# Expert weights packed by pairs on the host: two transfers of long rows in place of six

## The chip, the cores and the metric

The kernel runs on one core of a Trainium2 chip (trn2). The metric is device time in microseconds (us), the median of several runs; host work before the launch, such as arranging the arrays, is not in it.

## The reference

The program takes 1024 tokens of width 1024 through two blocks, all in float32. The first block is a latent attention mixer with a gated side input. The second is a mixer of two recurrences (a gated delta rule and a retention), then a hierarchical mixture of experts: a router picks one of 8 groups for each token and the best 2 of the 8 experts in it, so 2048 rows of work are spread over 64 experts. Only this last part is touched:

```python
gate = lax.ragged_dot(xs, w_gate, group_sizes)   # xs: the 2048 rows, sorted by expert
up = lax.ragged_dot(xs, w_up, group_sizes)       # w_gate, w_up: (64, 1024, 256)
y = lax.ragged_dot((silu(gate) * up), w_down, group_sizes)   # w_down: (64, 256, 1024)
out = jnp.zeros_like(ht).at[tok].add(y * weights[order][:, None])
```

Every expert's three matrices are 1 MB each, so 192 MB of weights are read once.

## The kernel before, in words

The stages run one behind the other, each engine with its own list of instructions: the attention block, then the projections and the two recurrences of the second block, then the expert stage (`moe_sp`, `moe_pe`, `moe_act`, `moe_dve`, `moe_pool`, lines 2872 to 3256), then the final sum and norm (`f_sp` and the others, from line 3274).

The expert stage goes over 32 pairs of experts, `N_FIX` = 32. A pair is worked on in 128 rows: 64 slots for either expert, about half of them filled; empty slots carry an index out of bounds, which the gather and the scatter skip. (Pairs beyond 32, for experts with more than their slots, are handled by loops in `more_pairs` that depend on the data; in the profiled execution their bodies do not run.) For a pair p:

- POOL gathers the pair's token rows from DRAM by an indirect DMA (line 3202) into one of `NB` = 2 buffers `rows`.
- PE turns the rows (`turn_rows`, line 2901), ACT and DVE copy them out with the norm's gain (lines 2975, 2977), PE multiplies them with the gate and up weights (`gate_up`, 32 matmuls, line 2912), ACT and DVE form silu(gate) times up (lines 2998, 3007), PE turns that (line 2921) and multiplies it with the down weights (`down`, 16 matmuls, line 2931), ACT and DVE copy the result out (line 3016).
- POOL scatters the result rows to DRAM by an indirect DMA (line 3207), from one of two buffers `y_out`.

PE's order in step p is: products of pair p, turning of the rows of pair p + 1, down products of pair p - 1, turning of the activations of pair p (`moe_pe`, lines 2950 to 2956). POOL's order is: gather of pair p + 2, scatter of pair p - 1 (lines 3225 to 3231); the scatter waits for the copies of the result, so the gather of the pair after stands behind it. ACT also squares each gathered row for its norm (line 2986).

The weights have `NG` = 4 buffers of a pair's gate and up matrices (32 KB per partition each) and 2 buffers of a pair's down matrices (16 KB per partition). SP issues their loads (`load_gu`, line 2846, and `load_d`, line 2850): a transfer for each matrix, in which a partition's share is one contiguous row of 8 KB. Pairs 0 and 1 (gate, up and down) and the gate and up weights of pairs 2 and 3 are loaded while the recurrences end (`d_sp`, before line 2150), where the stores of the token rows `x_d` go through the same queue. From pair 4 on, `moe_sp` waits until PE has finished the products of pair p - 4 before it issues the load of pair p, and until PE has finished the down products of the pair two before, for the down weights. PE waits for all four gate and up transfers of a pair on one semaphore (64, line 2940) and for both down transfers (32, line 2944). Between stages without work PE runs idle turns (line 160).

DMA engines: 16, each of which serves 8 partitions of a transfer over 128 partitions. SP's transfers go through one queue (q1 in the views), POOL's through another (q0).

Of the kernel before, what the change touches and what calls it, by code (L numbers as in the profile page):

```python
# [15 lines left out]
P = 128  # L16
# [14 lines left out]
EXPERTS, GROUPS, PER_GROUP, DE = 64, 8, 8, 256  # L31
# [71 lines left out]
def build(nc, A, out):  # L103

    ctx = ExitStack()
    with ctx:  # L106
        def sem(name):
            return ctx.enter_context(nc.semaphore(name))
# [3 lines left out]
        def sb(name, shape, off, dt=F32):  # L112
            return nc.alloc_sbuf_tensor_at(name, shape, dt, offset=base_off + off)
# [8 lines left out]
        def wait(eng, semaphore, value):  # L122

            if not isinstance(value, int):
                eng.wait_ge(semaphore, value)
                if eng.engine in (mybir.EngineType.Pool, mybir.EngineType.SP):
                    eng.sem_inc(s_alone, 1)
            elif value > 0:  # L130
                eng.wait_ge(semaphore, value)
# [1737 lines left out]
        NG, NB = 4, 2  # L1869
# [231 lines left out]
        def d_sp(sp):  # L2101
            for s in range(T + 3):
# [17 lines left out]
                if s == T:  # L2120
                    copied(sp, f"U{LEV - 1}", T - 1)
                    full(sp, "ST", T - 2)
                    dve_o.wait(sp, "mixed", T - 2)
                    load_gu(sp, 0)
                if s == T + 1:
                    dve_o.wait(sp, "mixed", T - 1)
                    copied(sp, "SR", T - 1)
                    full(sp, "ST", T - 1)
                    load_gu(sp, 1)
                    for p in range(2):  # L2130
                        load_d(sp, p)
                t = s - 2
                if 0 <= t < T:
                    copied(sp, "OUT0", t)
                    copied(sp, "OUT1", t)
                    sp.dma_start(x4_d[t * P:(t + 1) * P, :], res2[t % 2][:, :]).then_inc(s_x4st[t % 2], 16)
            full(sp, "OUT1", T - 1)
            load_gu(sp, 2)
            full(sp, "H1", T - 1)
            act_l.wait(sp, "sq", T - 1)  # L2140
# [668 lines left out]
        w_gu = [sb(f"w_gu{q}", [P, 2, 2, KD, DE], W_GU_AT[q]) for q in range(NG)]  # L2809
        w_d = [sb(f"w_d{q}", [P, 2, 2, D], W_D_AT[q]) for q in range(NB)]  # L2810
# [20 lines left out]
        s_load = [sem(f"w_gu_in{q}") for q in range(NG)]  # L2831
        s_loadd = [sem(f"w_d_in{q}") for q in range(NB)]
# [4 lines left out]
        s_xm = s_more = sem("more_tables_ready_then_more_pairs_done")  # L2837
        USES_G, USES = len(range(0, N_FIX, NG)), [len(range(q, N_FIX, NB)) for q in range(NB)]

        def expert_rows(w, e):  # L2840
            return A[w][0].rearrange("e (p k) n -> e p (k n)", p=P)[e]

        def load_gu(sp, p):
            for h in range(2):
                for i, w in enumerate(("w_gate_2", "w_up_2")):
                    sp.dma_start(w_gu[p % NG][:, h, i, :, :].rearrange("p k n -> p (k n)"), expert_rows(w, 2 * p + h)).then_inc(s_load[p % NG], 16)

        def load_d(sp, p):
            for h in range(2):
                sp.dma_start(w_d[p % NB][:, h, :, :].rearrange("p k n -> p (k n)"), expert_rows("w_down_2", 2 * p + h)).then_inc(s_loadd[p % NB], 16)  # L2850

        def m_free(eng, b, n):

# [6 lines left out]
        def more_pairs(eng, body, after=lambda n: None):  # L2860

            wait(eng, s_xm, 1)
            n = eng.value_load(more_i[0:1, 0:1], min_val=0, max_val=N_MORE)  # L2865
            with eng.If(n > 0):  # L2866
                with eng.Fori(0, N_MORE) as i:
                    with eng.If(i < n):
                        body(i)
                after(n)  # L2870
# [24 lines left out]
        def turn_rows(pe, n, q):  # L2895

            by_k = rows[q][:, :].rearrange("q (p k) -> q k p", k=KD)
            for j in range(2):
                m_free(pe, j, n)
                for k in range(4):  # L2900
                    mm = pe.transpose(ps[:, j, k * P:(k + 1) * P], by_k[:, 4 * j + k, :], ident)
                mm.then_inc(bank_full[j], 1)

        def gate_up(pe, n, q):

            for j in range(2):
                m_free(pe, j, n + 1)
            m_free(pe, 2, n)
            for k in range(KD):
                for h in range(2):  # L2910
                    half = slice(HB * h, HB * h + HB)
                    mm = pe.matmul(ps[half, 2, :].rearrange("p (g n) -> p g n", g=2), rows_t[:, k, half], w_gu[q][:, h, :, k, :],  # L2912
                                   start=(k == 0), stop=(k == KD - 1))
            mm.then_inc(bank_full[2], 1)

        def turn_act(pe, n):
            wait(pe, s_acts, n + 1)
            m_free(pe, 3, n)
            by_k = act_g[:, :].rearrange("q (p k) -> q k p", k=2)
            for k in range(2):  # L2920
                mm = pe.transpose(ps[:, 3, k * P:(k + 1) * P], by_k[:, k, :], ident)
            mm.then_inc(bank_full[3], 1)

        def down(pe, n, q):
            m_free(pe, 3, n + 1)
            for j in range(2):
                m_free(pe, 4 + j, n)
                for k in range(2):
                    for h in range(2):
                        half = slice(HB * h, HB * h + HB)  # L2930
                        mm = pe.matmul(ps[half, 4 + j, :], act_tt[:, k, half], w_d[q][:, h, k, j * BANK:(j + 1) * BANK], start=(k == 0), stop=(k == 1))  # L2931
                mm.then_inc(bank_full[4 + j], 1)

        def moe_pe(pe):
            def turn(p):
                pe.wait_ge(s_gath[p % NB], 16 * (p // NB + 1))
                turn_rows(pe, p, p % NB)

            def products(p):
                pe.wait_ge(s_load[p % NG], 64 * (p // NG + 1))  # L2940
                gate_up(pe, p, p % NG)

            def results(p):
                pe.wait_ge(s_loadd[p % NB], 32 * (p // NB + 1))
                down(pe, p, p % NB)
            turn(0)
            products(0)
            turn(1)
            turn_act(pe, 0)
            for p in range(1, N_FIX):  # L2950
                products(p)
                if p + 1 < N_FIX:
                    turn(p + 1)
                results(p - 1)
                turn_act(pe, p)
                more_pe(pe, p)
            results(N_FIX - 1)

            def body(i):
                wait(pe, s_gath[0], 16 * i + 16 * (USES[0] + 1))  # L2960
                turn_rows(pe, i + N_FIX, 0)
                wait(pe, s_load[0], 64 * i + 64 * (USES_G + 1))
                gate_up(pe, i + N_FIX, 0)
                turn_act(pe, i + N_FIX)
                wait(pe, s_loadd[0], 32 * i + 32 * (USES[0] + 1))
                down(pe, i + N_FIX, 0)
            more_pairs(pe, body)

        def half_rows(eng, n):
# [473 lines left out]
```

## Time and profile before

| | |
|---|---|
| Device time, median of 3 runs | 2100.64 us (2099.01 to 2103.1) |
| Profiled execution, first to last instruction (span) | 2099.1 us |
| Time of the profiled execution beside its span | not listed; the median stands 1.5 us above the span |
| PE, DVE, ACT, POOL busy over the span | 93%, 37%, 32%, 30% |
| Mean granted TensorE clock | 0.973 of full speed |
| Moved by DMA over the span | 367.14 MB in 101622 packets |

How to read it: the shares are means over stages of very different kinds. The expert stage is the last quarter of the span, from about 1557 us (first gathered rows turned) to about 2050 us (last down product); the final sum and norm take the rest. Views by stretch of time show that stage alone.

### The profile page before, as it was taken

What the parts mean: (1) busy time and instruction counts of PE and PEld (TensorE: products, weight loads), DVE (VectorE), ACT (ScalarE), POOL (GpSimd) and SP (SyncE); (2) the same over time, 40 slices, a digit from 0 to 9 for tenths busy, and PEclk for the clock granted to TensorE, in tenths of its full rate; (3) what the DMA queues carried; (4) which work ended last, traced back from release to release, by engine and by line L of the source; (5) the groups of instructions that cost most, each with busy time, mean ns of one, the idle gap of its engine ahead of it and who ended that gap; (6) DMA issues with size and microseconds to landing.
All of it is one profiled execution on the core that took longest, in us unless ns stands there. A gap on an engine that the chain in (4) does not pass through costs nothing. (4 is left out here: it accounts for less than half of the span.)

```text
span 2099.1 us, 31435 instructions
## 1 busy us (share of the span) xinstructions
PE 1942.7 (93%) x12039; PEld 1376.1 (66%) x12039; DVE 781.3 (37%) x1439; ACT 669.6 (32%) x1484; POOL 621.0 (30%) x674
## 2 busy tenths in 40 slices
PE   8999999999999989999999999999979888888885
PEld 7998887877787766888888766777653233333332
DVE  5233246666553442441113356656531111111114
ACT  5333145555323442332122243333213222222221
POOL 1235378242120110001003666666212112121111
PEclk9999999999999999999999999999999899998998
DMA  5103461211311144631432422121389999999997
GB/s 210 53 32 129 140 215 35 51 26 46 141 71 40 43 108 76 84 72 66 111 120 86 143 89 94 62 72 47 140 346 417 424 425 424 414 425 425 425 369 301
DMA packets 101622, 367.14 MB, mean 175 GB/s; under 512 B 18470, under 2 KB 41195, under 8 KB 74603
## 3 DMA queue, kind: packets, MB, share of 16 engines
q1 hardware_dynamic: 83632, 323.06, 42.5%
q0 software_dynamic: 16704, 42.10, 5.1%
q8 instruction: 98, 1.61, 0.3%
q14 instruction: 42, 0.34, 0.0%
q10 hardware_dynamic: 1146, 0.04, 0.0%
HBM read 320.98 MB, written 60.95 MB: 182 GB/s over the span
## 5 line engine op out<-in xcount | busy, mean ns | idle before, releaser
L2912 PE MATMUL ps<-w_gu,rows_t 128*64 128x512 f32 x1024 | 242.7, 629 | 28.2 <-DMA w_gu<-w_up 26.3
L2912 PEld LDWEIGHTS ps<-w_gu,rows_t 128*64 128x64 f32 x1024 | 75.0, 144 | 171.4 <-issue 142.4
L2931 PE MATMUL ps<-w_d,act_tt 128*64 128x512 f32 x512 | 127.5, 644 | 25.9 <-DMA w_d<-w_down 25.8
L3207 POOL DMA_INDIRECT y_d<-y_out,asg_i x32 | 32.4, 1013 | 378.2 <-DVE y_out L3016 378.2
L2352 PE MATMUL ps<-w_o,mix_t 128*128 128x512 f32 x256 | 123.0, 609 | 0.0
L3007 DVE SCALAR_TENSOR_TENSOR act_g<-ps,rs_c,act_g 128x256 f32<-128x256 f32 x32 | 15.5, 484 | 286.5 <-ACT act_g L2998 286.5
L1125 ACT ACTIVATE prob<-ps,stats 128x1024 f32<-128x1024 f32 (+7 forms) x128 | 94.5, 738 | 62.1 <-DVE stats L1088 61.7
L315 PE MATMUL ps<-tk_lo,h_hi 128*128 128x512 f32 x256 | 100.4, 392 | 3.0 <-DVE tk_lo L307 3.0
L315 PE MATMUL ps<-tk_hi,h_lo 128*128 128x512 f32 x256 | 100.3, 392 | 0.0
L315 PE MATMUL ps<-tk_hi,h_hi 128*128 128x512 f32 x256 | 100.2, 391 | 0.0
L1088 DVE TENSOR_REDUCE stats<-ps 128x1 f32<-128x1024 f32 (+7 forms) x128 | 97.0, 758 | 4.4
L487 PE MATMUL ps<-w_u_lo,x_hi 128*128 128x444 f32 (+2 forms) x256 | 93.0, 363 | 5.7 <-DVE x_lo L307 3.7
L2931 PEld LDWEIGHTS ps<-w_d,act_tt 128*64 128x64 f32 x512 | 36.5, 147 | 93.5 <-issue 63.1
L1003 PE MATMUL ps<-consts,prob 128*128 128x128 f32 x576 | 89.3, 277 | 6.8 <-DVE prob_t L1062 5.4
L487 PE MATMUL ps<-w_u_hi,x_lo 128*128 128x444 f32 (+2 forms) x256 | 92.0, 359 | 0.0
L487 PE MATMUL ps<-w_u_hi,x_hi 128*128 128x444 f32 (+2 forms) x256 | 91.8, 359 | 0.0
L834 POOL TENSOR_SCALAR stats<-stats 128x1 f32<-128x1 f32 (+1 forms) x40 | 8.3, 208 | 278.2 <-ACT junk_b L1397 102.7
L2998 ACT ACTIVATE act_g<-ps,rs_c 128x256 f32<-128x256 f32 x32 | 15.2, 474 | 232.8 <-PE ps L2912 232.8
L315 PE MATMUL ps<-h_lo,ch_hi 128*128 128x512 f32 x192 | 76.8, 400 | 8.9 <-DVE ch_lo L307 5.6
L1003 PEld LDWEIGHTS ps<-consts,prob 128*128 128x128 f32 x576 | 65.8, 140 | 19.9 <-ACT prob L1125 9.1
L1018 PE MATMUL ps<-prob_t,v_all 128*64 128x128 f32 x1152 | 77.0, 278 | 0.9 <-DVE prob_t L1062 0.9
L315 PE MATMUL ps<-k_lo,q_hi 96*128 96x512 f32 (+2 forms) x192 | 76.7, 400 | 1.1 <-ACTq L1129 1.1
(486 smaller groups left out, 4467.9 us busy)
## 6 DMA issues: line engine op xcount, KB each, us to landing
w_gu<-w_gate SPq DMA_DIRECT2D x64, 1024.0 KB, 19.4
w_gu<-w_up SPq DMA_DIRECT2D x64, 1024.0 KB, 22.5
w_d<-w_down SPq DMA_DIRECT2D x64, 1024.0 KB, 19.6
w_tk<-w_in SPq DMA_DIRECT2D x5, 2048.0 KB, 12.3
proj_d<-tok_o POOLq DMA_DIRECT2D x40, 256.0 KB, 2.3
tk_in<-proj_d SPq DMA_DIRECT2D x8, 1280.0 KB, 5.9
w_ch<-w_in SPq DMA_DIRECT2D x12, 512.0 KB, 10.4
proj_d<-conv_o POOLq DMA_DIRECT2D x12, 512.0 KB, 3.9
```

The source lines that it names most:

```text
L315: mm = pe.matmul(out_, a, b_, start=(n == 0), stop=(n == 3 * len(pairs) - 1))
L487: mm = pe.matmul(b[:, 0:U_COLS[g][1]], a[:, k, :], w[:, k, :], start=(n == 0), stop=(n == 3 * KD - 1))
L1003: mm = pe.transpose(b[:, (k - 4 * g) * P:(k - 4 * g + 1) * P], prob[j % 2][:, k * P:(k + 1) * P], ident)
L1018: mm = pe.matmul(ps[half, b, (i % 4) * P:(i % 4 + 1) * P], v_all[:, k, bass.ds(u * (2 * VD) + a * VD, VD)], prob_t[(2 * x + a) % 4][:, k, ...
L1088: v.tensor_reduce(nmax[j % 4], flat[:, 0:n], AX.X, ALU.max, negate=True).then_inc(s_max, 1)
L1125: act.activation(prob[j % 2][:, 0:n], flat[:, 0:n], ACT.Exp, bias=nmax[j % 4], accum_out=rsum[p][:, row(j), j % 2:j % 2 + 1]).then_inc(s_e ...
L2352: mm = pe.matmul(b, mix_t[:, k, :], w_o2[:, k, j * BANK:(j + 1) * BANK], start=(k == 0), stop=(k == KD - 1))
L2912: mm = pe.matmul(ps[half, 2, :].rearrange("p (g n) -> p g n", g=2), rows_t[:, k, half], w_gu[q][:, h, :, k, :], start=(k == 0), stop=(k == ...
L2931: mm = pe.matmul(ps[half, 4 + j, :], act_tt[:, k, half], w_d[q][:, h, k, j * BANK:(j + 1) * BANK], start=(k == 0), stop=(k == 1))
L2998: act.activation(act_g[:, :], ps[:, 2, 0:DE], ACT.Silu, scale=scale_of(c)).then_inc(s_actg, 1)
L3007: v.scalar_tensor_tensor(act_g[:, :], ps[:, 2, DE:], scale_of(c), act_g[:, :], ALU.mult, ALU.mult).then_inc(s_acts, 1)
L3207: pool.indirect_dma_start(out=y_d, out_offset=bass.IndirectOffsetOnAxis(ap=idx, axis=0), in_=y_out[q][:, :], in_offset=None, bounds_check= ...
```

## The change

The host makes two more arrays. In `pairs_gu` a pair of experts has 128 rows, one per partition, in which the partition's gate and up rows of both experts follow one another: 32 KB. In `pairs_d` the same is done for the down matrices: 16 KB. `load_gu` becomes one transfer of 4 MB in place of four of 1 MB, `load_d` one of 2 MB in place of two. The buffers in SBUF and what lies in them stay the same. PE's waits count 16 per pair in place of 64 and 32. The old arrays are still passed, for the loop bodies beyond 32 pairs, whose waits are set to the new counts. SP's order and its waits stay the same.

```diff
         def load_gu(sp, p):
-            for h in range(2):
-                for i, w in enumerate(("w_gate_2", "w_up_2")):
-                    sp.dma_start(w_gu[p % NG][:, h, i, :, :].rearrange("p k n -> p (k n)"), expert_rows(w, 2 * p + h)).then_inc(s_load[p % NG], 16)
+            sp.dma_start(w_gu[p % NG][:, :, :, :, :].rearrange("p h i k n -> p (h i k n)"), A["pairs_gu"][p]).then_inc(s_load[p % NG], 16)
 
         def load_d(sp, p):
-            for h in range(2):
-                sp.dma_start(w_d[p % NB][:, h, :, :].rearrange("p k n -> p (k n)"), expert_rows("w_down_2", 2 * p + h)).then_inc(s_loadd[p % NB], 16)
+            sp.dma_start(w_d[p % NB][:, :, :, :].rearrange("p h k n -> p (h k n)"), A["pairs_d"][p]).then_inc(s_loadd[p % NB], 16)
...
             def products(p):
-                pe.wait_ge(s_load[p % NG], 64 * (p // NG + 1))
+                pe.wait_ge(s_load[p % NG], 16 * (p // NG + 1))
                 gate_up(pe, p, p % NG)
 
             def results(p):
-                pe.wait_ge(s_loadd[p % NB], 32 * (p // NB + 1))
+                pe.wait_ge(s_loadd[p % NB], 16 * (p // NB + 1))
                 down(pe, p, p % NB)
...
-                wait(pe, s_load[0], 64 * i + 64 * (USES_G + 1))
+                wait(pe, s_load[0], 64 * i + (16 * USES_G + 64))
...
-                wait(pe, s_loadd[0], 32 * i + 32 * (USES[0] + 1))
+                wait(pe, s_loadd[0], 32 * i + (16 * USES[0] + 32))
...
+    by_pair = lambda w: arrays[w].reshape(EXPERTS // 2, 2, P, -1).transpose(0, 2, 1, 3)
+    arrays["pairs_gu"] = np.ascontiguousarray(np.stack([by_pair("w_gate_2"), by_pair("w_up_2")], axis=3).reshape(EXPERTS // 2, P, -1))
+    arrays["pairs_d"] = np.ascontiguousarray(by_pair("w_down_2").reshape(EXPERTS // 2, P, -1))
```

## Rows read from the trace of the kernel before

**Rows 1.** Busy time by stretch: PE, PEld, DVE, ACT, POOL, clock, DMA share, GB/s.

```profile
1600.00:1800.00 200.00, 173.47 (x790) 64.86 (x788) 35.07 (x86) 48.82 (x120) 39.97 (x54) 0.94 1.01 424
1800.00:2000.00 200.00, 168.49 (x746) 62.44 (x742) 27.45 (x58) 45.72 (x114) 35.17 (x48) 0.93 1.01 422
...
2020.00:2036.00 16.00, 15.77 (x66) 5.51 (x64) 1.87 (x3) 3.64 (x9) 0.57 (x1) 0.84 0.65 259
```

**Rows 2.** Waits of PE, 1500 to 2060 us: us in total, times, longest.

```profile
PE ps L2912 <- DMA w_gu<-w_up: 26.3, 12, 4.1
PE ps L2931 <- DMA w_d<-w_down: 25.8, 10, 5.5
...
PE ps L2901 <- DMA rows<-x_d,src_i: 5.1, 1, 5.1
```

**Rows 3.** Waits of SP, 1500 to 2060 us.

```profile
SPq L2850 <- PE ps L2931: 223.4, 30, 18.4
```

**Rows 4.** SP's issues in order of time: start, us, instruction.

```profile
1569.27 0.33 SPq L2846 DMA_DIRECT2D w_gu<-w_gate  x1
...
1580.25 0.33 SPq L2846 DMA_DIRECT2D w_gu<-w_gate  x1
```

**Rows 5.** PE in order of time, products of the last pair.

```profile
2034.41 7.09 PE L2912 MATMUL ps<-w_gu,rows_t 128*64 128x512 f32 x32 [0.23 <-DMA w_gu<-w_up]
```

**Rows 6.** DMA queues, 292 to 298 us: packets, MB, share of 16 engines.

```profile
q1 hardware_dynamic: 622, 2.55, 103.0%
```

**Rows 7.** DMA queues, 1520 to 1534 us, weights alone.

```profile
DMA packets 821, 5.94 MB, mean 424 GB/s; under 512 B 96, under 2 KB 96, under 8 KB 96
...
q1 hardware_dynamic: 821, 5.94, 100.5%
```

**Rows 8.** DMA queues, 1726 to 1732 us, a scatter and a gather beside weights.

```profile
q1 hardware_dynamic: 271, 1.99, 78.5%
q0 software_dynamic: 259, 0.55, 23.5%
```

**Rows 9.** DMA queues, 1720 to 2000 us.

```profile
q1 hardware_dynamic: 14897, 108.48, 91.9%
q0 software_dynamic: 5184, 9.67, 8.9%
```

**Rows 10.** The first gather and the first turning, in order of time.

```profile
1548.52 1.18 POOL L3202 DMA_INDIRECT rows<-x_d,src_i  x1 [7.27 <-DVE src_i L2671]
...
1557.24 1.97 PE L2901 MATMUL ps<-consts,rows 128*128 128x128 f32 x8 [5.14 <-DMA rows<-x_d,src_i]
```

**Rows 11.** DMA queues, 1552.8 to 1559.4 us, and (second row) 1562 to 1570 us.

```profile
q1 hardware_dynamic: 310, 2.27, 81.3%
...
q1 hardware_dynamic: 6, 0.03, 1.0%
```

**Rows 12.** DMA issues: count, KB each, us to landing; the last: 1562 to 1570 us.

```profile
w_gu<-w_gate SPq DMA_DIRECT2D x64, 1024.0 KB, 19.4
...
rows<-x_d,src_i POOLq DMA_INDIRECT x32, 9.3
...
w_gu<-w_gate SPq DMA_DIRECT2D x1, 1024.0 KB, 4.7
```

**Rows 13.** POOL's first scatter and next gather; PE's turnings of pairs 3 and 4.

```profile
1586.51 1.01 POOL L3207 DMA_INDIRECT y_d<-y_out,asg_i  x1 [10.52 <-DVE y_out L3016]
...
1588.68 1.12 POOL L3202 DMA_INDIRECT rows<-x_d,src_i  x1 [0.21 <-issue]
...
1592.27 1.15 PE L2901 MATMUL ps<-consts,rows 128*128 128x128 f32 x8
...
1604.39 1.15 PE L2901 MATMUL ps<-consts,rows 128*128 128x128 f32 x8
```

**Rows 14.** DMA queues, 1392 to 1395 us, rows of 10 KB.

```profile
q1 hardware_dynamic: 104, 1.06, 89.2%
```

More of the change, by code:

```diff
@@ L2838, in build @@
         USES_G, USES = len(range(0, N_FIX, NG)), [len(range(q, N_FIX, NB)) for q in range(NB)]
-        def expert_rows(w, e):
-            return A[w][0].rearrange("e (p k) n -> e p (k n)", p=P)[e]
         def load_gu(sp, p):
-            for h in range(2):
-                for i, w in enumerate(("w_gate_2", "w_up_2")):
-                    sp.dma_start(w_gu[p % NG][:, h, i, :, :].rearrange("p k n -> p (k n)"), expert_rows(w, 2 * p + h)).then_inc(s_load[p % NG], 16)
+            sp.dma_start(w_gu[p % NG][:, :, :, :, :].rearrange("p h i k n -> p (h i k n)"), A["pairs_gu"][p]).then_inc(s_load[p % NG], 16)
         def load_d(sp, p):
-            for h in range(2):
-                sp.dma_start(w_d[p % NB][:, h, :, :].rearrange("p k n -> p (k n)"), expert_rows("w_down_2", 2 * p + h)).then_inc(s_loadd[p % NB], 16)
+            sp.dma_start(w_d[p % NB][:, :, :, :].rearrange("p h k n -> p (h k n)"), A["pairs_d"][p]).then_inc(s_loadd[p % NB], 16)
         def m_free(eng, b, n):
```

## The prediction

> **What bounds the kernel now.** I read the busy times by stretch first, because the change touches only the loads of the expert weights. From 1600 to 2000 us the DMA engines are busy all the time (share 1.01) and move 422 to 424 GB/s, while PE is busy for 168 to 173 of 200 us [rows 1]. So the expert stage runs at the pace of the DMA engines. The waits agree: PE stands 26.3 us for gate and up weights and 25.8 us for down weights, and for gathered rows 5.1 us once, before the first pair [rows 2]. SP, which issues the loads, mostly waits for PE to free a buffer, 223.4 us at the down loads alone [rows 3], so the issuing is not the limit.
>
> The saturated stretch begins when SP issues the loads of pair 5 at 1580.25 us (pair 4's went out at 1569.27 onto an empty queue) [rows 4] and ends when pair 31's gate and up weights land: PE starts on them at 2034.41, after a wait of 0.23 us [rows 5]. The share falls to 0.65 after 2020 us [rows 1]. What comes behind follows PE and is untouched. The end therefore moves with two things: when the stretch starts (PE's first pair sets that) and how long the engines need for its bytes.
>
> **What a piece costs.** Two pure stretches give the price of a packet. In 6 us 622 pieces of 4 KB passed at 103.0% of 16 engines: 6 × 16 × 1.030 / 622 = 159 ns each as recorded, and the records overlap by 3.0%, about 4.5 ns [rows 6]. In 14 us 725 pieces of 8 KB and 96 semaphore packets passed at 100.5% [rows 7]. With the small ones at 9 ns (an estimate: the constant found here), a piece takes (14 × 16 × 1.005 − 0.9) / 725 = 309 ns. The 4096 bytes between the two cost 150 ns, so 27.3 bytes per ns and engine, and 159 − 150 = 9 ns are left as a constant per piece, of which the overlap hides about 4.5. On this line 32 KB take some 1209 ns and 16 KB some 607 ns.
>
> **The change, part by part.**
> Fewer pieces. Each engine serves 8 of the 128 partitions. For a pair it now moves 32 pieces and 4 semaphore packets (gate, up) and 16 and 2 (down); after, 8 and 1, and 8 and 1. That is 32 pieces and 4 semaphore packets fewer: 32 × 4.5 + 4 × 6 = 0.17 us a pair (0.13 and 0.04). In the saturated stretch lie 27 gate and up loads and 30 down loads: 27 × 0.13 + 30 × 0.04 = 4.7 us. With nothing hidden (9 ns each) it is 32 × 9 + 4 × 9 = 0.32 us a pair, 9 us in all; if the constant is not per piece, 0. I take 4.7, since the overlap stands in the same row as the duration.
>
> Fewer issues. Four of six DMA instructions of SP go, at 0.33 us or a little more each [rows 4]. SP's waits for PE hide them; without that cover they would be some 1.3 us a pair. The new semaphore steps (16 for 64 and for 32) cost nothing: PE waited for all transfers of a buffer already. The packing is done on the host, outside the time.
>
> The first gather. The DMA engines serve POOL's queue (gathers, scatters) and SP's in turn, one packet each: in 6 us where both were busy, SP's queue passed 271 packets and POOL's 259 [rows 8]. Over 280 us POOL's had 5184 and SP's 14897 [rows 9]. A pair has 16 × 54 = 864 of SP's, so these are 17.2 pairs, 16.24 us each; and 5184 over the 18 scatters and 18 gathers issued there is 288 = 16 × 18, nine packets per engine for each, about half of them full rows. The gather of pair 0 is issued at 1548.52, and PE starts on it at 1557.24 [rows 10], while the weights of pairs 2 and 3 still come in: from 1552.8 to 1559.4 SP's queue moved 2.27 MB, after 1562 only 6 packets [rows 11]. With 309 ns between them the nine packets need 9 × 0.31 + 4 × 0.16 = 3.5 us. With 1209 ns they would need 11.6, but after some five such pieces (2.27 MB are 4.3 per engine) the weights are through and the rest runs free, so the gather lands about 6 us after its first packet: 2.5 us later (1.5 if the weights end earlier, 4 if a full piece stands ahead of it). PE idles there already, and nothing covers it; the loads of pairs 4 and 5 are issued behind PE's first products, so the saturated stretch starts 2.5 us later.
>
> The later gathers. With large pieces a pair has 18 packets per engine on SP's queue (8 + 8 + 2) and 18 on POOL's, alternating: 8 × 1.21 + 8 × 0.61 + 1.3 for rows = 15.9 us from a scatter's first packet to the gather's last, against 18 × 0.31 + 1.3 = 6.9 now. A gather lands 9.3 us after its issue [rows 12] and is issued 2.2 us behind the scatter (1586.51, 1588.68) [rows 13], so both are done 11.5 us after the scatter's issue, 4.6 of them before the first packet. After: 4.6 + 15.9 = 20.5 us. PE wants the rows of that gather, pair 4's, at 1604.39 [rows 13], 17.9 us after the scatter's issue: it would stand 2.6 us, and more on the next pairs, since at its own 12.12 us a pair (1592.27 to 1604.39) it runs ahead of 15.9. That eats the backlog of the weights queue, in which a transfer lands 19.4 us after its issue instead of 4.7 on an empty queue [rows 12]. While backlog is left, a late PE costs nothing, since the engines stay busy; when the queue runs dry, POOL's packets run free and PE catches up. I take 0.5 us of empty engines on five pairs, 2.5 us; the ends are 0 (never dry) and 2.2 us (4.7 less the 2.5 that 1 MB needs) on each of 27 pairs, 59 us. I stay near the lower end because the balance restores itself.
>
> [...] I give that less than 0.01, inside B.
>
> **Sum**, against a span of 2099.1 us, 1.5 below the median of 2100.64 that I count from: −4.7 + 2.5 + 2.5 = +0.3, so 2101.0 us. About 0.2%, 4.2 us, is what a measurement here can tell from no change.
>
> **Rivals.**
> A, the forecast: the saving is real and given back by late gathers. 2097 to 2105. Chance 0.45 (0.02 faster, 0.40 same, 0.03 slower).
> B, the gathers stay hidden (large pieces are served in smaller turns, or slack swallows the delay), or the constant is wholly per piece: 2100.6 − 4.7 = 2095.9, down to 2100.6 − 9 = 2091.6. For it: at 16.24 us a pair the 17.9 us become 17.9 + 2 × 4.12 = 26.1, more than 20.5. Against it: the strict turns [rows 8] and the first gather, which has no slack. Chance 0.25 (0.23 faster, 0.02 same).
> C, slower: the gather takes the place of the weights as what PE waits for. Its place is the turning of a pair's rows, ahead of the down products; it decides once POOL's queue lies more than 26.1 − 20.5 = 5.6 us behind. Then the buffers are full, SP issues late and the engines stand empty, say 0.6 us on each of 27 pairs: −4.7 + 2.5 + 16 = +14, 2114, from 2106 to 2125. For it: 18 packets against 18 leave POOL's queue no reserve. Against it: empty engines let that queue catch up. Chance 0.21.
> D, the pieces are cut to 8 KB again on their way: only semaphore packets go, 1 us, 2100. Chance 0.04, same.
> E, larger pieces move more slowly. The largest here, 10 KB, took 0.892 × 16 × 3 / 104 = 412 ns [rows 14], 40 ns per KB against 38.6: 4% of the 14.9 us of weights a pair (0.919 of 16.24 [rows 9]) is 0.6 us, 17 in all, plus 5 for the gathers: 2123. Those transfers came onto an idle queue, so they speak weakly. Chance 0.05. [...]
>
> **Numbers.** Faster 0.25 (B, a little of A), same 0.46 (A, D, a little of B), slower 0.29 (C, E, a little of A). The range 2092 to 2114 holds A and D, nearly all of B and half of C; it leaves out E and the far half of C.
>
> **What would show it.** Right: 32 and 16 KB pieces at 430 GB/s or more where SP's queue runs alone; PE's first turning of rows some 2.5 us later; gathers that land 15 us or more after issue; PE's waits moved from weights to rows; a DMA share just under 1. Wrong: gathers that land as now, a first pair that starts as now, or a share well below 0.97 between 1600 and 2000 us.

## The result and the profile after

The changed kernel takes 2118.52 us (median of 4 runs, 2116.03 to 2120.32) against 2101.15 of the kernel before beside it: a ratio of 1.0085, interval 1.0071 to 1.0099. It is slower by 17.4 us; the forecast was 2101.0 in a range that ended at 2114. The profiled execution took 2118.41 us, its span 2116.7, 17.6 more than before. In the changed file the numbers of these lines are 6 lower: products L2906, down products L2925, turnings L2895, scatter L3201, gather L3196.

The busy times by stretch of the changed kernel come first (PE, PEld, DVE, ACT, POOL, clock, DMA share, GB/s); they answer to [rows 1].

```profile
1560.00:1600.00 40.00, 34.95 (x154) 14.77 (x156) 5.15 (x10) 11.63 (x29) 6.79 (x10) 0.86 0.65 258
1600.00:1800.00 200.00, 165.82 (x744) 63.11 (x742) 33.47 (x82) 48.34 (x115) 37.64 (x52) 0.94 0.99 418
1800.00:2000.00 200.00, 164.48 (x746) 62.99 (x740) 27.14 (x59) 44.31 (x111) 35.74 (x49) 0.95 0.97 406
...
1710.00:1720.00 10.00, 7.80 (x34) 3.81 (x36) 1.78 (x4) 3.16 (x8) 0.95 (x1) 0.83 0.62 232
1820.00:1830.00 10.00, 7.01 (x27) 2.88 (x28) 1.78 (x4) 2.65 (x7) 0.00 (x0) 0.83 0.33 104
```

The same view of the kernel before has this row for the start of the stage, which was not shown ahead:

```profile
1560.00:1600.00 40.00, 37.49 (x171) 14.62 (x173) 5.15 (x10) 13.14 (x30) 8.04 (x12) 0.95 0.80 321
```

The last two columns tell how far the engines fell behind. By 2000 us they have moved (321 − 258) × 40 + (424 − 418) × 200 + (422 − 406) × 200 us·GB/s = 2.5 + 1.2 + 3.2 = 6.9 MB less than before, which is 16.3 us at 424 GB/s: nearly the whole difference. (The last pair's products come 20.6 us later; 3.0 of these come back behind the stage, where 61.7 us are left to the end instead of 64.7.) The deficit is not spread over the pairs. It sits in three places: the start, and two stretches of 10 us in which the engines stood empty for about 4.5 us ((424 − 232) × 10 / 424) and 7.5 us ((424 − 104) × 10 / 424).

What PE and SP wait for, 1500 to 2080 us (in total, times, longest), answers to [rows 2, 3]:

```profile
PE ps L2895 <- DMA rows<-x_d,src_i: 76.1, 27, 9.7
```

```profile
SPq L2844 <- PE ps L2925: 395.8, 30, 18.8
SPq L2841 <- PE ps L2906: 93.8, 9, 31.1
```

PE no longer waits for weights at all; the 52.1 us of before are gone, and 76.1 us for gathered rows stand in their place, on 27 pairs instead of one. SP waits longer for PE at the down loads, 395.8 us instead of 223.4.

The issues of the changed kernel (count, KB each, median us to landing), against [rows 12]:

```profile
w_gu<-pairs_gu SPq DMA_DIRECT2D x32, 4096.0 KB, 21.5
w_d<-pairs_d SPq DMA_DIRECT2D x32, 2048.0 KB, 13.1
rows<-x_d,src_i POOLq DMA_INDIRECT x32, 22.3
y_d<-y_out,asg_i POOLq DMA_INDIRECT x32, 16.8
```

A gather lands 22.3 us after its issue, instead of 9.3 before. The DMA queues of the changed kernel show why. The first two rows are 1540 to 1548 us, the weights alone; the other two are 1655 to 1661 us, weights beside a scatter and a gather (packets, MB, share of 16 engines):

```profile
DMA packets 112, 3.37 MB, mean 421 GB/s; under 512 B 3, under 2 KB 3, under 8 KB 10
q1 hardware_dynamic: 112, 3.37, 97.6%
...
q1 hardware_dynamic: 88, 2.49, 96.3%
q0 software_dynamic: 89, 0.03, 1.9%
```

Of the 112 packets 102 are pieces of 32 KB and 7 of 4 KB (the sizes and the 3.37 MB give the count): (8 × 16 × 0.976 − 7 × 0.159) / 102 = 1.21 us each, as the prediction's line had it. Beside POOL's queue the turns go one for one, 88 to 89, as in [rows 8]. POOL's 89 packets take only 1.9% of the time, since 82 of them hold 4 bytes and take 9 ns each (0.03 MB in all); the rest of it they wait. The records of the single packets show the turns themselves: in these 6 us each of the 71 pieces of 32 KB starts within 5 ns of the end of a packet of POOL's.

The 16 engines, with eight rows of a transfer for each, and the two queues, which the text ahead of the prediction takes as given, show in the packet records of the kernel before. From 1520 to 1534 us [rows 7] the records fall into 16 chains, in each of which a packet starts some 3 ns before the one ahead of it ends; in 78 of 80 cases eight pieces of 8 KB lie between two semaphore packets of a chain. All 821 packets there, with weights alone under way, are q1's; q0 moved 42.10 MB over the span, and POOL's transfers add up to 42.1 (25.3 of its stores, 16.8 for the full rows of gathers and scatters). The turns show in the same way: in the 6 us of [rows 8] 492 of the 514 steps from packet to packet in a chain lead from one queue to the other, and in the changed kernel, from 1655 to 1661 us, all 161. From the start of one packet of POOL's to the start of the next in its chain it is 0.31 us before and 1.22 us after (medians of these two stretches).

PE, POOL and SP in order of time (start, us, instruction, idle before); the first row answers to [rows 10]:

```profile
1561.75 1.97 PE L2895 MATMUL ps<-consts,rows 128*128 128x128 f32 x8 [9.67 <-DMA rows<-x_d,src_i]
...
1678.91 1.15 PE L2895 MATMUL ps<-consts,rows 128*128 128x128 f32 x8 [1.71 <-DMA rows<-x_d,src_i]
...
2054.97 7.09 PE L2906 MATMUL ps<-w_gu,rows_t 128*64 128x512 f32 x32
```

```profile
1652.09 1.01 POOL L3201 DMA_INDIRECT y_d<-y_out,asg_i  x1 [9.73 <-DVE y_out L3010]
...
1654.26 1.13 POOL L3196 DMA_INDIRECT rows<-x_d,src_i  x1 [0.21 <-issue]
```

```profile
1699.95 17.81 SPq L2844 DMA_DIRECT2D w_d<-pairs_d  x2
1717.80 0.43 SPq L2841 DMA_DIRECT2D w_gu<-pairs_gu  x1
...
1809.91 19.06 SPq L2844 DMA_DIRECT2D w_d<-pairs_d  x2
1829.02 0.43 SPq L2841 DMA_DIRECT2D w_gu<-pairs_gu  x1
```

The first turning starts 4.5 us later than before, the last pair's products 20.6 us later [rows 5]. From the scatter at 1652.09 to the turning that uses the gather behind it lie 26.8 us. And the SP rows stand exactly at the two empty stretches: two down loads in one go, the second of which waits for PE's down products, with the next gate and up load behind them. These are the pairs at which the `while` of `moe_sp` (3, then 2, then 1 pairs apart) comes one closer. The kernel before does the same at the same pairs:

```profile
1686.39 20.37 SPq L2850 DMA_DIRECT2D w_d<-w_down  x4
1706.81 0.43 SPq L2846 DMA_DIRECT2D w_gu<-w_gate  x1
```

There weights that were issued earlier and had not landed yet filled the 20 us at the first place wholly (425 GB/s from 1700 to 1720), and at the second nearly: this row of the kernel before loses (424 − 410) × 40 / 424 = 1.3 us, which the share of 1.01 over 200 us [rows 1] does not show.

```profile
1800.00:1840.00 40.00, 33.44 (x154) 12.69 (x150) 6.62 (x15) 10.03 (x26) 5.87 (x8) 0.96 0.99 410
```

### The profile page after: what moved, and what is told of

Read it like the earlier page. It is cut to its first block and busy times, and to the rows that moved or that the text cites. A ratio compares the mean times of both kernels' runs of the same rounds, so it can differ in the third digit from the quotient of the medians.

```text
span 2116.7 us, 31307 instructions
## 1 busy us (share of the span) xinstructions
PE 1942.6 (92%) x12039; PEld 1380.0 (65%) x12039; DVE 781.0 (37%) x1439; ACT 669.4 (32%) x1484; POOL 621.9 (29%) x674
## 3 DMA queue, kind: packets, MB, share of 16 engines
q0 software_dynamic: 16704, 42.10, 5.1%
## 5 line engine op out<-in xcount | busy, mean ns | idle before, releaser
L2906 PE MATMUL ps<-w_gu,rows_t 128*64 128x512 f32 x1024 | 229.9, 602 | 1.9 <-DVE rows_t L2971 1.9
L2906 PEld LDWEIGHTS ps<-w_gu,rows_t 128*64 128x64 f32 x1024 | 72.3, 138 | 134.1 <-issue 132.3
L3201 POOL DMA_INDIRECT y_d<-y_out,asg_i x32 | 32.4, 1012 | 394.5 <-DVE y_out L3010 394.5
L2925 PE MATMUL ps<-w_d,act_tt 128*64 128x512 f32 x512 | 133.9, 671 | 0.5 <-issue 0.5
L2895 PE MATMUL ps<-consts,rows 128*128 128x128 f32 x256 | 44.6, 328 | 76.1 <-DMA rows<-x_d,src_i 76.1
L2895 PEld LDWEIGHTS ps<-consts,rows 128*128 128x128 f32 x256 | 36.4, 200 | 103.3 <-DMA rows<-x_d,src_i 99.2
L2925 PEld LDWEIGHTS ps<-w_d,act_tt 128*64 128x64 f32 x512 | 38.2, 154 | 74.4 <-issue 71.9
## 6 DMA issues: line engine op xcount, KB each, us to landing
w_d<-pairs_d SPq DMA_DIRECT2D x32, 2048.0 KB, 13.1
```

Of the source, the lines that this page charges most:

```text
L3201: pool.indirect_dma_start(out=y_d, out_offset=bass.IndirectOffsetOnAxis(ap=idx, axis=0), in_=y_out[q][:, :], in_offset=None, bounds_check= ...
```

## The experiments

The theory after this reading: nine packets of a gather and nine of a scatter each wait for one piece of weights in turn; with pieces of 32 and 16 KB gathers come too late, PE with them, PE's buffers come free late, and the weights queue, which has too little backlog left (weights issued and not yet landed), runs dry where SP's order holds a load back. Rivals: the new layout in HBM is read more slowly; the fewer, larger transfers themselves cost; all of it is the first gather. Each run stands beside runs of the kernel before on the same chip (median 2099.9 to 2100.5 us; 2101.15 for the change itself), and is judged by its ratio to those.

| run | us | ratio to before (95%) | gather lands after, us, 1640 to 2000 |
|---|---|---|---|
| packed, 8 KB pieces | 2099.76 | 0.9996 (0.9987 to 1.0005) | 9.3 |
| original arrays, fewer transfers, 8 KB | 2098.39 | 0.9994 (0.9985 to 1.0003) | 9.5 |
| packed, gate and up 8 KB, down 16 KB | 2097.22 | 0.9986 (0.9977 to 0.9995) | 11.1 |
| packed, 16 KB | 2096.99 | 0.9985 (0.9976 to 0.9994) | 14.0 |
| gate and up 32 KB, down 8 KB | 2101.11 | 1.0004 (0.9995 to 1.0013) | 16.3 |
| the change (32 and 16 KB) | 2118.52 | 1.0085 (1.0071 to 1.0099) | 22.6 |

**Layout and transfers.** The packed arrays, read in column slices that leave pieces of 8 KB (down likewise; in this run and all others PE's semaphore counts follow the number of transfers):

```diff
-            sp.dma_start(w_gu[p % NG][:, :, :, :, :].rearrange("p h i k n -> p (h i k n)"), A["pairs_gu"][p]).then_inc(s_load[p % NG], 16)
+            row, cut = w_gu[p % NG][:, :, :, :, :].rearrange("p h i k n -> p (h i k n)"), 4 * KD * DE // 4
+            for j in range(4):
+                sp.dma_start(row[:, j * cut:(j + 1) * cut], A["pairs_gu"][p][:, j * cut:(j + 1) * cut]).then_inc(s_load[p % NG], 16)
...
```

> The packed arrays are kept, but each pair is loaded again by four transfers (gate, up) and two (down), each of which takes 8 KB of every partition's packed row. Theory (turns): POOL's queue gets one packet for every weight packet, so the size of a piece alone decides; with 8 KB pieces the gathers land after about 9.3 us again, PE waits for weights (about 50 us) and for rows once (5 us), and the time is that of the kernel before, 2101 us, within 3. Rival (layout): rows at a pitch of 32 KB in HBM, or where the new arrays lie, make the loads slower; then the time stays at 2114 to 2118 us with PE waiting for weights.

And the reverse, the original arrays with three transfers for a pair, the two experts as a middle dimension, so that the pieces stay at 8 KB (down likewise):

```diff
-            for h in range(2):
-                for i, w in enumerate(("w_gate_2", "w_up_2")):
-                    sp.dma_start(w_gu[p % NG][:, h, i, :, :].rearrange("p k n -> p (k n)"), expert_rows(w, 2 * p + h)).then_inc(s_load[p % NG], 16)
+            for i, w in enumerate(("w_gate_2", "w_up_2")):
+                sp.dma_start(w_gu[p % NG][:, :, i, :, :].rearrange("p h k n -> p h (k n)"),
+                             A[w][0].rearrange("e (p k) n -> p e (k n)", p=P)[:, 2 * p:2 * p + 2, :]).then_inc(s_load[p % NG], 16)
...
```

> Merged transfers without larger pieces: the arrays as before the change, gate of both experts in one transfer, up of both in one, down of both in one, each with two pieces of 8 KB per partition. Theory (turns): pieces of 8 KB, so the time of the kernel before less what 3 fewer semaphore packets save (3 x 6 ns x 28 pairs = 0.5 us): 2100 to 2102 us, gathers landing after about 9.3 us. Rival (merging): fewer and larger transfers, which land as a whole, cost the time themselves: 2108 to 2118 us.

Both intervals hold 1. Neither the layout nor fewer transfers (three for a pair; the change has two) make the change slow. The second run is 1.6 us below its range, within the noise of its ratio.

**The size of the pieces.** The cut of the first run with 4, 2 or 1 slices for gate and up and 2 or 1 for down:

> The packed arrays, with the gate and up row of a pair in two transfers of 16 KB pieces, down as in the changed kernel (16 KB). Theory (turns): 27 weight packets per engine and pair against POOL's 18, so POOL's queue keeps a reserve; scatter and gather need 18 x 0.61 + 1.3 = 12.3 us from first to last packet, the gathers land after about 14 to 16 us, within their slack of some 26 us less the scatter ahead of them; PE starts the first turning 1.5 to 2.5 us later than before; 2098 to 2104 us. Rival (layout or merging): the loss follows the number of transfers merged, and half of it stays, about 2109 us.

> One part of the change alone: the down weights in one transfer of 16 KB pieces, gate and up in four transfers of 8 KB pieces from the packed array. Theory (turns): 42 weight packets per engine and pair, the gathers land after about 10 to 11 us and stay hidden; 8 pieces and a semaphore packet fewer a pair give 30 x 0.04 = 1.3 us; 2099 to 2101 us. Rival (merging): a third of the loss, about 2107 us.

> The gate and up rows of a pair as one transfer with pieces of 32 KB, the down rows as two transfers with pieces of 8 KB: one engine has 27 weight packets a pair then, as in the run with pieces of 16 KB throughout (2097 us, rows landing after 14.0 us), but the largest piece is 32 KB. Theory, one packet of each queue in turn: a gather's 10 packets wait behind as many weight packets whose mean is shorter than in the changed kernel (about 0.9 us against 1.1), so that rows land after some 18 us and the time lies between, 2100 to 2110. Rival (only the number of packets counts): 2096 to 2099, rows landing after 14 us. Rival (the largest piece decides): 2115 to 2120.

The table's last column rises with the pieces, and the time falls a little with their number until the last two rows. Two runs came out below their ranges: 16 KB throughout at 2096.99 us (2098 to 2104 were expected) and 16 KB for the down weights alone at 2097.22 (2099 to 2101). The saving of the second is 3 us by its ratio, instead of the 1.3 expected, though its interval (1 to 5 us) holds that too. The run with gate and up in 32 KB differs from the changed kernel only in that a pair's down rows come as two transfers, and it is 17.4 us faster. Its busy times by stretch and PE's waits:

```profile
1560.00:1600.00 40.00, 34.75 (x156) 14.68 (x158) 5.15 (x10) 11.63 (x29) 6.79 (x10) 0.88 0.65 261
1600.00:1800.00 200.00, 174.01 (x786) 64.57 (x780) 35.20 (x85) 50.64 (x122) 38.24 (x52) 0.94 1.01 428
1800.00:2000.00 200.00, 171.88 (x764) 64.00 (x766) 28.02 (x61) 46.30 (x116) 38.09 (x52) 0.93 1.01 424
```

```profile
PE ps L2908 <- DMA w_gu<-pairs_gu: 24.7, 11, 3.9
...
PE ps L2927 <- DMA w_d<-pairs_d: 23.8, 9, 4.5
```

It starts as badly as the changed kernel (0.65 from 1560 to 1600), and then the engines have no long empty stretch: PE waits for weights again, 48.5 us. The rival by which the largest piece decides (2115 to 2120) falls, and so does the one by which the number of packets alone does (2096 to 2099, rows after 14 us): rows land after 16.3 us. Set against the changed kernel, what differs is how many of the weights' packets a pair has against POOL's 18 for each engine: 18 in the changed kernel, so that POOL's queue has no time over, 27 here (8 + 1 and twice 8 + 1). The traces bear this out. Of the 200 stretches of 2 us from 1600 to 2000 us, POOL's queue passed fewer than half as many packets as SP's, and so had time over, in 57 here, in 57 of the run with 16 KB throughout (27 packets as well) and in 121 of the kernel before, but in 10 of the changed kernel, six of them right behind its two empty stretches.

**The first gather and the later ones, apart.** Small pieces for the loads that precede the first gathers (the diff), and the reverse, large pieces for these alone (the 1 and the 4, or the 2, change places):

```diff
...
+            cut = 4 * KD * DE // (4 if p < NG else 1)
+            for j in range(4 * KD * DE // cut):
+                sp.dma_start(row[:, j * cut:(j + 1) * cut], A["pairs_gu"][p][:, j * cut:(j + 1) * cut]).then_inc(s_load[p % NG], 16)
...
+            cut = 4 * D // (2 if p < NB else 1)
...
```

> The changed kernel, in which only the loads that stand beside the first two gathers (gate and up of pairs 0 to 3, down of pairs 0 and 1) are cut into 8 KB pieces again. Theory: the first turning is back at its place (about 4.5 us earlier, PE's first wait for rows 5 us), the later gathers stay late: 2118.5 - 4.5 = 2114 us, 2112 to 2116. Rival (the start is made up for later, since PE waits for rows anyway): 2117 to 2119 us.

> Only the loads that precede the first gathers (gate and up of pairs 0 to 3, down of pairs 0 and 1) have the large pieces; all later loads are cut to pieces of 8 KB. This is the reverse of the run with the first loads small (2109.4 us). Theory: it pays for the late first gather alone, and with pieces of 8 KB behind it the later gathers catch up: the first turning some 9.5 us after PE became free, the engines emptier from 1560 to 1600 (share 0.65), and the time 4 to 5 us above the kernel before, 2103 to 2107. Rival (the late first gather is what upsets the stage, and the delay stays for all pairs): 2112 or more. Rival (the start is hidden): 2099 to 2102.

First small: 2109.39 us, ratio 1.0044 (1.0031 to 1.0057); 9.1 us below the changed kernel, twice what was expected and outside both ranges. In the profiled execution the first turning comes 7.3 us sooner than in the changed kernel (1554.41 us), though PE's wait ahead of it is only 4.5 us shorter (5.16 instead of 9.67); the other 2.8 us come from the stages ahead, which are unchanged. Whether the other executions have them too is not known. First large: 2105.63, 1.0026 (1.0016 to 1.0037), inside its 2103 to 2107. PE's waits for rows and two stretches of the run with the first loads small:

```profile
PE ps L2901 <- DMA rows<-x_d,src_i: 69.4, 27, 5.2
```

```profile
1560.00:1600.00 40.00, 37.70 (x180) 14.73 (x178) 5.15 (x10) 12.96 (x29) 7.81 (x12) 0.98 0.86 348
...
1810.00:1820.00 10.00, 7.76 (x26) 3.38 (x26) 1.35 (x3) 2.04 (x7) 0.00 (x0) 0.66 0.21 85
```

And PE's waits of the run with the first loads large:

```profile
PE ps L2931 <- DMA w_d<-pairs_d: 27.1, 10, 4.7
...
PE ps L2912 <- DMA w_gu<-pairs_gu: 24.8, 11, 4.6
...
PE ps L2901 <- DMA rows<-x_d,src_i: 9.7, 1, 9.7
```

So the late first gather alone costs some 5.5 us (0.26% of 2100); behind it the stage recovers, and PE waits for weights as in the kernel before. The large pieces behind it cost 9.2 us, their saving already taken off, and bring empty stretches by themselves: besides the one shown, 1700 to 1710 us has 280 GB/s. The sum of the two, 14.7, is 3 us short of the 17.9 that the ratio of the change gives. The intervals are wide enough for that (2 to 3 us each way); that a late start makes the later lateness worse is likely, not shown.

**POOL's order.** The gather of pair p + 2 is issued ahead of the scatter of pair p − 2, right behind which it stood until now:

```diff
-                if p > 0:
-                    store(p - 1)
+                if p > 1:
+                    store(p - 2)
...
+            store(N_FIX - 2)
             store(N_FIX - 1)
```

In the changed kernel, in the kernel before as a control, and in the run with the first loads small:

> The changed kernel (32 and 16 KB pieces) with POOL's order turned: the gather of pair p + 2 is issued ahead of the scatter of pair p - 2, where it used to stand behind the scatter of the pair after that one's. Theory (turns, POOL's queue late): the gather no longer waits for the scatter's nine turns, lands after 12 to 15 us, PE's waits for rows fall from 76 us to under 20, of which about 10 are the first pair's; only the first pair's 4.5 us and a saving of 5 us are left: 2098 to 2104 us. Rival (POOL's queue is short of turns in all, 18 against 18 per pair, whatever their order): the waits move but stay, PE then waits for scatters or rows, 2112 to 2120 us.

> Control: the kernel before the change with the same new order on POOL. Its gathers are hidden already, so both theories expect the time before, 2100.4 us, within 3.

> Both at once: gathers ahead of scatters, and small pieces for the loads beside the first gathers. Theory: both costs are gone and the saving of the larger pieces is left, 2100.4 - 4.7 = 2095.7 us, 2094 to 2098. Rival (turns short in all): 2107 us or more.

The changed kernel with this order takes 2101.96 us, ratio 1.0005 (0.9997 to 1.0014); the control 2100.32, 0.9997 (0.9989 to 1.0006); both repairs together 2096.31, 0.9981 (0.9973 to 0.9990). So 16.6 us come back by an order on a queue that does nothing for the kernel before. How it does so was only half as expected. Waits and three stretches of the first of the three:

```profile
ACT y_out L3010 <- DMA y_d<-y_out,asg_i: 116.4, 25, 9.3
DVE y_out L3010 <- DMA y_d<-y_out,asg_i: 92.5, 18, 9.3
...
PE ps L2895 <- DMA rows<-x_d,src_i: 49.0, 18, 9.7
...
PE ps L3110 <- DVE x_col L3186: 26.0, 16, 3.8
```

```profile
1560.00:1600.00 40.00, 36.71 (x164) 14.98 (x164) 5.15 (x10) 12.24 (x30) 6.79 (x10) 0.90 0.70 284
1600.00:1800.00 200.00, 171.85 (x764) 64.95 (x764) 34.48 (x84) 48.34 (x119) 38.64 (x52) 0.93 1.01 428
1800.00:2000.00 200.00, 168.76 (x766) 63.65 (x763) 27.84 (x60) 45.23 (x113) 38.13 (x52) 0.96 0.98 417
```

The rows still land 20 us after their issue, not 12 to 15, and PE still waits 49 us for them, not under 20. The pieces between POOL's packets are as long as before; only the scatter's packets no longer stand right ahead of the gather's. The lateness has moved to the scatters, as the rival had it: they land after 27.1 us instead of 16.8, ACT and DVE now wait 116.4 and 92.5 us for them before they copy the next results out, and PE 26.0 us for DVE instead of 13.3. But the rival's time, 2112 to 2120 us, did not come with it. The rows are there a little sooner, and that is nearly enough: the share from 1600 to 1800 is back at 1.01, and of the two empty stretches only 5.0 us of the second are left (211 GB/s from 1810 to 1820). So PE's 49.0 us of waits for rows cost next to nothing here where the engines are busy (share 1.01, 428 GB/s from 1600 to 1800). The run with both repairs is no different in this: its rows land after 19.7 us, PE waits 43.8 us for them, and it still loses 4.9 us from 1810 to 1820 (216 GB/s).

**SP's order.** Three pairs apart to the end, in the changed kernel, in the kernel before, and with all repairs; then the changed kernel with the two places moved:

```diff
-                while downs <= p - (3 if p < 12 else 2 if p < 18 else 1):
+                while downs <= p - 3:
```

```diff
-                while downs <= p - (3 if p < 12 else 2 if p < 18 else 1):
+                while downs <= p - (3 if p < 9 else 2 if p < 24 else 1):
```

> The changed kernel, with SP's order of the loads held at three pairs apart to the end (a pair's gate and up load never stands behind a down load that waits for PE's down products). Theory: the engines stood empty twice, about 4 us at 1710 to 1720 and 7.5 us at 1820 to 1830, because the next gate and up load was issued only when the down load ahead of it was let go (1717.80 and 1829.02); without that order both stretches go and the time is about 2109 us (2105 to 2113), the first stretch at 1560 to 1600 staying as it is. Rival (the rows come late by the turns alone, and PE waits for them whatever SP issues when): 2117 to 2119, with the same 113 us of PE's waits for rows.

> Control: the kernel before with the same order of SP's loads, three pairs apart to the end. Both theories: no difference from the kernel before, 2098 to 2103 us, since a backlog of transfers of about 20 us hides the late issue there. If it is faster by more than 2 us, the order was a cost of its own and the run beside it has to be read against this one.

> The changed kernel with all three repairs: pieces of 8 KB for the loads that precede the first gathers, the gather of a pair issued ahead of the scatter two pairs back, and SP's loads three pairs apart to the end. Theory: with these the run with the first two repairs (2096.3 us) loses its last empty stretch at 1810 (about 4 us): 2092 to 2096. Rival (the order is worth nothing once the gathers come first): 2096 to 2097.

> The changed kernel with the two places at which SP's order comes one pair closer moved from pairs 12 and 18 to pairs 9 and 24. Theory: the weights queue runs dry where a gate and up load is put behind a down load that waits for PE, so the two empty stretches move with it, from 1710 to 1720 and 1820 to 1830 to about 1660 and 1935, and there is none near 1715 and 1825; the time stays within 4 us of the changed kernel, 2114 to 2122. Rival (the queue runs dry there because the delays of the gathers have added up by then): the empty stretches stay near 1715 and 1825, whatever the order.

Three of these missed their number. Three apart to the end took 2115.12 us (1.0082, 1.0069 to 1.0095), not 2105 to 2113; the control took 2110.49 (1.0054, 1.0042 to 1.0066), 10 us more than the kernel before; with all repairs 2103.95 (1.0017, 1.0008 to 1.0025). The order is needed at the end of the stage: with it left out, four pairs' down loads wait for PE behind the last gate and up load. The row from 2000 to 2040 us of the control shows it (share 0.76), while the row of the changed kernel with this order, 1810 to 1830, has no empty stretch left (nor has 1700 to 1720, 432 GB/s). PE's waits for rows hardly changed, 73.5 us instead of 76.1 (the 113 us of the expectation stand in no view), so lateness of the rows alone does not empty the engines. In the control the 1.3 us at the second place are gone as well: 425 GB/s from 1800 to 1820, where the kernel before has 398.

```profile
2000.00:2040.00 40.00, 34.12 (x152) 12.23 (x149) 3.74 (x6) 8.52 (x22) 7.66 (x11) 0.91 0.76 299
```

```profile
1810.00:1830.00 20.00, 15.41 (x67) 5.45 (x64) 2.27 (x5) 3.77 (x10) 2.94 (x4) 0.91 1.01 429
```

Against its control the changed kernel is slower by 4.6 us (2115.12 − 2110.49) instead of 17.4. The difference points to the order, but a cost of its own at the end lies over it. The run with the places moved does not have this fault. It took 2119.30 us (1.0090, 1.0076 to 1.0104), as expected, and its stretches and SP's issues are these:

```profile
1660.00:1670.00 10.00, 10.00 (x40) 4.05 (x40) 2.31 (x6) 3.16 (x8) 1.21 (x2) 0.73 0.55 203
1710.00:1720.00 10.00, 9.08 (x44) 3.25 (x42) 1.09 (x3) 2.02 (x4) 2.94 (x4) 1.00 0.98 416
1820.00:1830.00 10.00, 6.51 (x26) 3.11 (x26) 2.02 (x5) 2.37 (x7) 0.00 (x0) 0.83 1.01 432
1910.00:1930.00 20.00, 16.66 (x82) 6.50 (x80) 3.36 (x8) 5.05 (x12) 5.25 (x8) 1.00 0.66 247
```

```profile
1646.85 20.57 SPq L2844 DMA_DIRECT2D w_d<-pairs_d  x2
1667.46 0.43 SPq L2841 DMA_DIRECT2D w_gu<-pairs_gu  x1
```

The empty stretches moved with the places, to 1660 and 1910 to 1930, and 1710 and 1820 are full. They belong to SP's order, in a kernel whose weights queue has too little backlog to cover it.

**The best pieces.** 16 KB, with 8 KB for the first loads (as above), without and with POOL's new order:

> Pieces of at most 16 KB (gate and up in two transfers, down in one), and 8 KB for the loads that precede the first gathers. Theory: the run with 16 KB throughout (2097.0 us) had gathers that landed in time (14.0 us) and lost only the first one's delay; without it some 1 to 2 us more are gained: 2094.5 to 2096.5. Rival (the fewer packets are all that counts): 2097 to 2098.

> As the run before it in this call, and POOL issues the gather of a pair ahead of the scatter two pairs back. Theory: with pieces of 16 KB the gathers are in time already, so the order on POOL's queue is worth nothing: the same 2094.5 to 2096.5. If it is faster by more than 1.5 us, gathers were still late on some pairs.

2095.68 us, 0.9977 (0.9967 to 0.9987), and 2096.22, 0.9986 (0.9977 to 0.9994). Both are faster than both kernels, the first by 0.23%, and POOL's order adds nothing there, as expected. Two stretches of the first of the two:

```profile
1600.00:1800.00 200.00, 174.93 (x800) 65.58 (x796) 36.24 (x88) 50.04 (x123) 39.43 (x53) 0.96 1.01 428
1800.00:2000.00 200.00, 169.72 (x742) 62.44 (x744) 26.96 (x57) 45.53 (x112) 36.46 (x50) 0.92 1.01 425
```

The same share as in [rows 1], with 3 to 4 GB/s more: that is what fewer packets are worth when nothing else is lost.

## Why the prediction was wrong

**The saving was of the right size.** The pieces cost what the line said (32 KB 1.21 us), and where little is lost to the gathers the time falls by 3 to 5 us: 0.15% with 16 KB throughout, 0.23% with the first loads small. With the large pieces and both repairs it falls by 0.19%, an empty stretch of 4.9 us still in it. The term was −4.7 for the large pieces; by the same sum 16 KB are worth 27 × 0.084 + 30 × 0.042 = 3.5 us. In the 6 us from 1655 all 71 pieces of 32 KB follow a packet of POOL's, so the single turns of [rows 8] stand with the large pieces too.

**The first gather was sized too low.** The term was +2.5 us. The first turning came 4.5 us late, above the 4 that the prediction allowed for a full piece ahead of it, and with the loads of pairs 4 and 5 issued late and the clock granted at 0.86 instead of 0.95 from 1560 to 1600 (half of full speed for 11.0 us of these 40 instead of 4.2, by the clock records, where PE had stood for 9.67 us instead of 5.14) the start alone is worth 5.5 us, by the run with only the first loads large. The gather of pair 0 lands 13.2 us after its issue instead of 8.7, some 8.9 us after its first packet at 1552.8 where the sum had about 6: SP's pieces went on until about 1559.4, 0.6 us longer than the sum had them, and the rest took another 2.3 us to land, for which the sum had next to nothing. The run with gate and up in 32 KB, which starts as late, is 4.1 us above the run with 16 KB throughout (2101.11 − 2096.99); its down pieces are smaller, so this is a rough check only.

**The later gathers were the step that failed.** The prediction put 2.5 us on them, because "the balance restores itself": when the queue runs dry, POOL's packets run free and PE catches up. Three things in it did not hold. First, the delay. It was worked out as 20.5 us from the scatter's issue to the gather's landing, against 17.9 us (at the start of the stage) and later 26.1 at which PE would want the rows; in the trace the turning comes 26.8 us after the scatter, with a wait of 1.7 us right ahead of it and one of 5.1 for the pair before. The sum took the mean of both pieces for the 18 turns and started from an empty POOL queue; at 15.9 us of turns in a pair of some 16 us that queue is hardly ever without work, as the count of the 2 us stretches above shows. That what is behind on one pair is handed on to the next is worked out from this, not shown by a view. Second, the balance. PE waits for rows on 27 pairs and never for weights, so the backlog that had hidden everything shrank and did not come back. Before it was 19.4 − 4.7 = 14.7 us [rows 12]; now a down load lands after 13.1 us, of which some 7.2 (an estimate: the 4.7 of 1 MB and 2.5 for another) would be its own on an empty queue, so about 6 are left. Third, and missing from the working altogether: what the backlog had been hiding in the kernel before. SP's order comes one pair closer at two pairs, and each time a gate and up load stands behind a down load that waits for PE for some 20 us. With the backlog of before that was nearly free (0 and 1.3 us); with what was left of it the engines stood empty for 4.5 and 7.5 us, 12 us for a term of 2.5. The run with the places moved shows this cause.

**The rivals.** C is what happened: PE waits for rows ahead of the down products, SP issues late, the engines stand empty. Its total, +14, is near the measured +17.4, and its range held it. That nearness is luck in part: it was priced as 0.6 us on each of 27 pairs, and the trace has the loss in three places. Its chance was 0.21, because "empty engines let that queue catch up" was given more weight than "18 packets against 18 leave POOL's queue no reserve". B falls for this kernel but is the case of the runs with 16 KB. D and E fall: 102 pieces of 32 KB were counted, at the 1.21 us of the line, and the layout alone gives 0.9996. E's price was misread besides: its pieces have 10240 bytes, so that 412 ns would be 7% above the line and not 4%, and the 412 are a mean drawn up by a few long ones; the median of the 104 is 385 ns, on the line. The 6 ns that the sum took for a semaphore packet had no row; in the records of the changed kernel a piece starts 6 ns after the start of the 9 ns packet ahead of it.

**The signs.** PE's waits moved from weights to rows and gathers that land 15 us or more after their issue stood as the prediction listed them for its forecast; the share "just under 1" did too (0.99 and 0.97). The first turning came 4.5 us later instead of 2.5. The 430 GB/s of SP's queue alone did not show as such: 421 from 1540 to 1548, at a share of 97.6%, which at a full share would be 431 (an estimate from that row). These signs do not tell A from C. What would have is the share in stretches of 10 us: an average of 200 us hid an empty stretch of 4.5 us as a share of 0.99 instead of 1.01.

## What to carry to other kernels

Here two queues shared the DMA engines in single turns (88 packets beside 89, 271 beside 259) and so lent each other their piece size. With pieces of 32 KB in place of 8 KB, 1.21 us in place of 0.31, the packets of the other queue followed each other at 1.22 us in place of 0.31, and its gathers landed after 22.3 us in place of 9.3. So count the turns of the queue on which the latency matters, and cut the large pieces only as large as that latency allows (here 16 KB, and 8 KB where a gather has no slack). Before a change that eats a backlog, look for what the backlog hides: at the two places where SP's next issue stood behind a wait of some 20 us, the engines lost 0 and 1.3 us while 14.7 us of older transfers filled them, and 4.5 and 7.5 us when about 6 were left. And an order written out by hand can be tested by moving its places: what moves with them belongs to it.

## What was not expected of the hardware

One for one meant one packet whatever its size: a packet of POOL's queue with 4 bytes in it took a turn like one of 4 KB, 89 packets with 0.03 MB, 82 of them of 4 bytes, beside 88 of SP's with 2.49 MB in the same 6 us. And beyond 16 KB no run gained more: the one with 32 and 16 KB and both repairs (2096.31 us) and the runs with 16 KB and the first loads small (2095.68 and 2096.22) are the same, and from 1600 to 1800 us the first two move 428 GB/s alike, while the latency of the other queue went on growing, from 14.0 to 22.6 us. What the larger pieces would give without the 4.9 us that this run still loses at SP's second place is not shown.
